# Two banks for the value products of a stick-breaking attention, two for the products woven into it, and row turns inside the next output product

### What does this kernel compute?

```python
z = rms_norm(x, norm_g) @ w_in                  # 1024 -> 3328 columns
sb_o = stick_breaking(q, k, v)                  # 8 heads x 64, strictly causal
win_o = window attention(...)                   # 8 heads x 64, 2 KV heads
mixed = concat(sb_o * silu(sb_gate), win_o * silu(win_gate))
y = x + mixed @ w_out

def stick_breaking(q, k, v, q_pos, k_pos):
    z = einsum('bqhd,bkhd->bhqk', q, k) * HEAD_DIM ** -0.5
    mask = k_pos[None, :] < q_pos[:, None]
    log_keep = where(mask, log_sigmoid(-z), 0.0)
    after = cumsum(log_keep, axis=3, reverse=True) - log_keep
    w = where(mask, exp(log_sigmoid(z) + after), 0.0)
    return einsum('bhqk,bkhd->bqhd', w, v)
```

### What does the change do?

The value products of even heads go to one bank and those of odd heads to another, and a head's first value product waits for the sum of the head two before it. The woven pieces have two banks in place of three: each gate or output product takes the bank that the one before it did not, and a row turn takes the bank that the product around it does not use. The row turn of an output block stands in the middle of the next product (after four of its eight steps) and not behind the next output product or its first half; those of a phase's last block move into the next phase, and only the last turn of all stands alone. The steps are laid out in the slots in this order, and the split of a weight block waits, in slots, for the end of the block three before.

```diff
--- before.py
+++ after.py
@@ -1238,10 +1238,10 @@
 class Piece:
 
 
-    def __init__(self, number, kind, phase, b, m, first, cols, chunk):
-        self.number, self.kind, self.phase, self.b, self.m = number, kind, phase, b, m
+    def __init__(self, kind, phase, b, m, first, cols, chunk):
+        self.kind, self.phase, self.b, self.m = kind, phase, b, m
+        self.inner = None
         self.first, self.cols, self.chunk = first, cols, chunk
-        self.bank, self.turn = number % 3, number // 3
         self.atoms = DT if kind in (GATE, OUT) else 1
         self.cost = 0.00135 * cols if kind in (GATE, OUT) else 0.44
         self.slots = []
@@ -1250,42 +1250,65 @@
         return self.slots[-1]
 
 
+FLOW_BANKS = 2
+
+
 def flow_pieces():
 
 
 
 
-    pieces, chunk = [], 0
+    pieces, steps, chunk, bank = [], [], 0, 0
+    pending, used = [], [0] * FLOW_BANKS
     halves = lambda b: [(0, 272), (272, 272)] if b == 0 else [(0, SB)]
 
     def add(kind, phase, b, m, first=0, cols=0):
-        pieces.append(Piece(len(pieces), kind, phase, b, m, first, cols, chunk))
+        p = Piece(kind, phase, b, m, first, cols, chunk)
+        if pending:
+            p.inner = Piece(*pending.pop(0))
+            pieces.append(p.inner)
+        pieces.append(p)
+        return p
 
     for phase in range(PHASES):
+        mine = []
         if phase < NSB:
             for m in range(DT):
                 for first, cols in halves(phase):
-                    add(GATE, phase, phase, m, first, cols)
+                    mine.append(add(GATE, phase, phase, m, first, cols))
                 chunk += 1
         if phase:
             for m in range(DT):
                 for first, cols in halves(phase - 1):
-                    add(OUT, phase, phase - 1, m, first, cols)
-                    if m and first == 0:
-                        add(ROWS, phase, phase - 1, m - 1)
+                    mine.append(add(OUT, phase, phase - 1, m, first, cols))
+                pending.append((ROWS, phase, phase - 1, m, 0, 0, chunk))
                 chunk += 1
-            add(ROWS, phase, phase - 1, DT - 1)
             if phase == 1:
                 for half in range(2):
-                    add(SROWS, phase, phase - 1, half)
-    for phase, (lo, hi) in FILL_SPAN.items():
-        mine = [p for p in pieces if p.phase == phase]
-        total, done = sum(p.cost * p.atoms for p in mine), 0.0
+                    pending.append((SROWS, phase, phase - 1, half, 0, 0, chunk))
+        order = []
         for p in mine:
-            for _ in range(p.atoms):
-                p.slots.append(lo + int(done * (hi - lo) / total))
-                done += p.cost
-    return pieces
+            order += [(p, nth) for nth in range(DT // 2)] + ([(p.inner, 0)] if p.inner else [])
+            order += [(p, nth) for nth in range(DT // 2, DT)]
+        if phase == NSB:
+            pieces.append(Piece(*pending.pop(0)))
+            order.append((pieces[-1], 0))
+        lo, hi = FILL_SPAN[phase]
+        total, done = sum(p.cost for p, _ in order), 0.0
+        for p, nth in order:
+            p.slots.append(lo + int(done * (hi - lo) / total))
+            done += p.cost
+            if nth == 0:
+                if p.kind in (GATE, OUT):
+                    bank = 1 - bank
+                p.bank = bank if p.kind in (GATE, OUT) else 1 - bank
+                p.turn = used[p.bank]
+                used[p.bank] += 1
+        steps += order
+    assert not pending
+    for number, p in enumerate(pieces):
+        p.number = number
+    return pieces, steps
 
 
 class Flow:
@@ -1310,7 +1333,10 @@
         self.q_in = [sem(f"q_in{e}") for e in range(2)]
         self.k_in = [sem(f"k_in{n}") for n in range(3)]
         self.v_in = [sem(f"v_in{n}") for n in range(3)]
-        self.pieces = flow_pieces()
+        self.pieces, self.steps = flow_pieces()
+        self.at = {}
+        for p, nth in self.steps:
+            self.at.setdefault(p.slots[nth], []).append((p, nth))
         chunks = {}
         for p in self.pieces:
             if p.kind in (GATE, OUT):
@@ -1673,13 +1699,13 @@
         res = [sb(f"c_res{n}", [P, QB, P]) for n in range(RES)]
         score = [ctx.enter_context(nc.psum_tensor(f"c_score{h}", [P, SB], F32)) for h in range(2)]
         turn_ps = [ctx.enter_context(nc.psum_tensor(f"c_turn{h}", [P, SB], F32)) for h in range(2)]
-        o_ps = ctx.enter_context(nc.psum_tensor("c_o", [P, SB], F32))
-        flow_ps = [ctx.enter_context(nc.psum_tensor(f"c_flow{n}", [P, SB], F32)) for n in range(3)]
+        o_ps = [ctx.enter_context(nc.psum_tensor(f"c_o{e}", [P, SB], F32)) for e in range(2)]
+        flow_ps = [ctx.enter_context(nc.psum_tensor(f"c_flow{n}", [P, SB], F32)) for n in range(FLOW_BANKS)]
         scored, keep_ready, take_ready, scanned, weighted = (
             sem("c_" + n) for n in ("scored", "keep_ready", "take_ready", "scanned", "weighted"))
         turned, hi_ready, lo_ready, mixed = (sem("c_" + n) for n in ("turned", "hi_ready", "lo_ready", "mixed"))
         o_lo_out, o_ready, o_stored = sem("c_o_lo_out"), sem("c_o_ready"), [sem("c_o_stored0"), sem("c_o_stored1")]
-        flow_ready, flow_free = sem("c_flow_ready"), [sem(f"c_flow_free{n}") for n in range(3)]
+        flow_ready, flow_free = sem("c_flow_ready"), [sem(f"c_flow_free{n}") for n in range(FLOW_BANKS)]
         sig_ready, gate_stored = sem("c_sig_ready"), [sem("c_gate_stored0"), sem("c_gate_stored1")]
         m_in, gated, m_hi_ready, m_lo_ready = [sem("c_m_in0"), sem("c_m_in1")], sem("c_gated"), sem("c_m_hi"), sem("c_m_lo")
         res_in, y_stored = [sem(f"c_res_in{n}") for n in range(RES)], s.y_stored
@@ -1728,7 +1754,10 @@
 
         def split_slot(j):
 
-            return None if j < 2 else flow.chunks[j - 2].slots[0] + 1
+            if j < 2:
+                return None
+            freed = [p.end() for p in pieces if p.chunk == j - 3 and p.kind in (GATE, OUT)]
+            return max([flow.chunks[j - 2].slots[0] + 1] + freed)
 
         def splits(c):
 
@@ -1891,7 +1920,7 @@
             def finish(u):
                 act.wait_ge(mixed, 4 * u.number + 4)
                 after(act, o_stored[u.e], 16 * (u.head // 2))
-                act.activation(o_sum[u.e][HD:P, :], o_ps[HD:P, :], ACT.Copy).then_inc(o_lo_out, 1)
+                act.activation(o_sum[u.e][HD:P, :], o_ps[u.e][HD:P, :], ACT.Copy).then_inc(o_lo_out, 1)
 
             def split_w_hi(j):
                 if j >= 3:
@@ -1921,7 +1950,7 @@
                 b, j = divmod(n, DT)
                 act.wait_ge(gated, n + 1)
                 if j == 0 and b:
-                    act.wait_ge(flow_ready, [p for p in pieces if p.phase == b and p.kind != GATE][-1].number + 1
+                    act.wait_ge(flow_ready, [p for p in pieces if p.phase == b and p.kind == OUT][-1].number + 1
                                 if b < NSB - 1 else [p for p in gates if p.b == b][-1].number + 1)
                 act.activation(flow.hi[mix_home(b)][:, MIX_ORDER[j], 0:m_cols(b)], o_in[n % 2][:, 0:m_cols(b)],
                                ACT.Copy).then_inc(m_hi_ready, 1)
@@ -1971,7 +2000,7 @@
 
             def finish(u):
                 dve.wait_ge(o_lo_out, u.head + 1)
-                dve.tensor_tensor(o_sum[u.e][0:HD, :], o_ps[0:HD, :], o_sum[u.e][HD:P, :],
+                dve.tensor_tensor(o_sum[u.e][0:HD, :], o_ps[u.e][0:HD, :], o_sum[u.e][HD:P, :],
                                   ALU.add).then_inc(o_ready, 1)
 
             def silu(p):
@@ -2046,12 +2075,12 @@
                 pe.wait_ge(lo_ready, c + 1)
                 if n == 0:
                     if u.diagonal:
-                        after(pe, o_ready, u.head)
+                        after(pe, o_ready, u.head - 1)
                     pe.wait_ge(flow.v_in[u.number % 3], 16 * (u.number // 3 + 1))
                 cols = slice(P * n if u.diagonal else 0, SB)
                 v = flow.v[u.number % 3][:, n, :]
-                pe.matmul(o_ps[:, cols], v, w_hi[n][:, cols], start=(u.diagonal and n == 0), stop=False)
-                pe.matmul(o_ps[:, cols], v, w_lo[n][:, cols], start=False, stop=(u.last and n == QB - 1)).then_inc(mixed, 1)
+                pe.matmul(o_ps[u.e][:, cols], v, w_hi[n][:, cols], start=(u.diagonal and n == 0), stop=False)
+                pe.matmul(o_ps[u.e][:, cols], v, w_lo[n][:, cols], start=False, stop=(u.last and n == QB - 1)).then_inc(mixed, 1)
 
             def flow_atom(p, nth):
 
@@ -2097,13 +2126,11 @@
                     turn(c)
                 if 0 <= c + 8 < SB_SLOTS:
                     front(c + 8)
-                for p in pieces:
-                    for nth, slot in enumerate(p.slots):
-                        if slot == c:
-                            if p.kind in (GATE, OUT):
-                                flow_atom(p, nth)
-                            else:
-                                flow_rows(p)
+                for p, nth in flow.at.get(c, []):
+                    if p.kind in (GATE, OUT):
```

(3 more changed lines are left out.)

### Where does the old version spend its time?

How to read it: one execution, slowest core, us unless ns; L and a number is a source line. 1 busy time by engine, 2 the same in 40 slices (tenths; PEclk the granted TensorE clock), 3 DMA queues, 4 the chain that set the end, 5 groups by cost and what they waited for, 6 DMA issues and landing times.

```text
span 1488.0 us, 23500 instructions
## 1 busy us (share of the span) xinstructions
PE 1378.8 (93%) x7794; PEld 1167.1 (78%) x7794; DVE 1036.6 (70%) x1467; ACT 893.0 (60%) x1927; POOL 582.2 (39%) x481
## 2 busy tenths in 40 slices
PE   4999977999989999889998999999999999999988
PEld 3887766888878878779877998778888777777767
DVE  4666664667667676553678777888878988888931
ACT  5743333545545545343677777778777877777831
POOL 2020000200101101043656554776655776655742
PEclk9999998999999999979999999999999999999999
DMA  7125656554635546386788865765765654445633
GB/s 272 38 100 214 241 180 193 159 144 139 177 111 149 164 138 169 112 258 185 203 234 240 245 188 156 209 197 154 227 175 165 188 175 131 135 122 144 184 117 106
DMA packets 267534, 254.37 MB, mean 171 GB/s; under 512 B 22448, under 2 KB 198184, under 8 KB 266648
## 3 DMA queue, kind: packets, MB, share of 16 engines
q1 hardware_dynamic: 267416, 252.88, 57.2%
HBM read 165.84 MB, written 87.16 MB: 170 GB/s over the span
## 4 chain that ended last, share of the span: by engine, by line
PE 42%; issue 5%; POOL 3%; ACT 3%; DVE 2%; DMA 1%; SPq 0%; POOLq 0%; DVEq 0%; ACTq 0%
PE c_flow L2073 7%; PE c_flow L2074 7%; PE c_flow L2075 6%; PE c_turn L2040 6%; PE c_o L2053 4%; PE c_score L2028 4%; PE c_score L2029 3%; PE c_o L2054 3%; POOL c_weight L1852 2%; ACT cache_k_rows L1881 1%; PE c_flow L2088 1%; ACT f_keep L1878 1%; DMA gateT<-c_part 1%; PE c_score L2031 1%; ACT c_w_hi L1889 1%
## 5 line engine op out<-in xcount | busy, mean ns | idle before, releaser
L1852 POOL TENSOR_TENSOR c_weight<-cache_k_rows,f_kept 128x512 f32<-128x512 f32 (+2 forms) x320 | 306.2, 985 | 73.9 <-PE c_turn L2040 66.7
L1961 DVE TENSOR_TENSOR_SCAN f_kept<-f_keep,f_kept,c_score 128x513 f32<-128x513 f32 x192 | 245.1, 1277 | 38.7 <-ACT cache_k_rows L1881 31.1
L1359 POOL TENSOR_TENSOR f_w_lo<-f_w_raw,f_w_hi 128x1024 fp32r<-128x1024 f32 x64 | 153.5, 2399 | 252.8 <-ACT f_w_hi L1355 252.8
L1889 ACT ACTIVATE c_w_hi<-c_turn 128x512 fp32r<-128x512 f32 (+1 forms) x320 | 171.6, 537 | 104.0 <-PE c_turn L2040 100.7
L1969 DVE TENSOR_TENSOR c_w_lo<-c_turn,c_w_hi 128x512 fp32r<-128x512 f32 (+1 forms) x320 | 191.4, 598 | 56.2 <-ACT c_w_hi L1889 53.2
L1881 ACT ACTIVATE cache_k_rows<-c_score 128x512 f32<-128x512 f32 (+2 forms) x320 | 173.2, 541 | 38.2 <-POOL c_weight L1852 38.0
L104 PE MATMUL b_ps<-XH,w_w_hi 128*128 128x512 f32 (+1 forms) x480 | 178.7, 372 | 0.0
L76 POOL TENSOR_TENSOR w_w_lo<-w_w_raw,w_w_hi 128x1024 fp32r<-128x1024 f32 x18 | 43.4, 2410 | 345.2 <-ACT w_w_hi L71 345.2
L2040 PE MATMUL c_turn<-ident,c_weight 128*128 128x128 f32 x1088 | 172.7, 274 | 4.2 <-POOL c_weight L1852 3.2
L1878 ACT ACTIVATE f_keep<-c_score 128x512 f32<-128x512 f32 (+2 forms) x320 | 171.2, 535 | 7.4 <-PE c_score L2031 3.8
L106 PE MATMUL b_ps<-XH,w_w_lo 128*128 128x512 f32 (+1 forms) x480 | 169.8, 354 | 0.0
(11 more groups left out here) (238 smaller groups left out, 3140.9 us busy)
## 6 DMA issues: line engine op xcount, KB each, us to landing
f_k<-k_parts SPq DMA_DIRECT2D x80, 256.0 KB, 4.3
f_v<-v_parts SPq DMA_DIRECT2D x80, 256.0 KB, 2.7
f_w_raw<-in_w_in SPq DMA_DIRECT2D x32, 512.0 KB, 4.3
f_q<-q_parts SPq DMA_DIRECT2D x64, 256.0 KB, 5.3
f_w_raw<-in_w_out SPq DMA_DIRECT2D x32, 512.0 KB, 4.0
w_w_raw<-in_w_in SPq DMA_DIRECT2D x18, 512.0 KB, 4.7
k_parts<-b_part SPq DMA_DIRECT2D x16, 512.0 KB, 3.1
v_parts<-b_vpart SPq DMA_DIRECT2D x16, 512.0 KB, 3.4
```

The lines of the kernel that those rows point to most:

```text
L1852: pool.tensor_tensor(weight[:, u.number % 2, j, 0:n], take[:, j, 0:n], kept[:, j, 1:n + 1], ALU.mult).then_inc(weighted, 1)
L1889: act.activation(w_hi[n][:, cols], turn_ps[c % 2][:, cols], ACT.Copy).then_inc(hi_ready, 1)
L1961: dve.tensor_tensor_scan(kept[:, j, down], keep[:, c % 2, down], score[c % 2][:, 0:1].to_broadcast([P, n]), above, ALU.mult, ALU.bypass).t ...
```

### How fast was the old version?

| what | value |
|---|---|
| time, median of 3 runs | 1497.9 us (1497.15 to 1500.11) |
| span of the profiled execution | 1488.0 us |
| own time of the profiled execution | not listed apart from the three runs |
| PE (TensorE) busy | 1378.8 us, 93% |
| DVE (VectorE) busy | 1036.6 us, 70% |
| ACT (ScalarE) busy | 893.0 us, 60% |
| POOL (GpSimd) busy | 582.2 us, 39% |
| mean granted TensorE clock | 0.979 |

### What was predicted before the run?

The prediction took TensorE to set the pace where the change acts, and summed 1497.9 - 10 (head waits) + 4 (gate stage) + 1.5 (narrow output products) + 0.5 (tail) = 1494 us, range 1485 to 1503 us.

### What happened to the run time?

The kernel now needs 1.1% less time.

The changed kernel takes 1480.11 us (median of 5 runs, 1476.9 to 1486.11) against 1498.77 us (median of 5, 1497.15 to 1500.11): medians 18.7 us apart. The ratio is put at 0.9885, 95% interval 0.9864 to 0.9906, about 17 us or 1.15% faster. The prediction had 4 us. A later set of runs of the same kernel gave 0.9876 (0.9855 to 0.9897).

A forecast was written before the change was run, and what follows sets the result against it.

The forecast's parts named there:

- TensorE sets the pace there: Where the change acts, TensorE's idle time is small and scattered, so a wait removed or added moves the end.
- the head wait goes: At head changes, banks for even and odd heads remove the first value product's wait, 17.3 us in 21 waits.
- only 60% of the wait comes back, 10 us: Heads: an estimated 60% of the wait, 10 us, is gained; some stalls reappear as waits for scans, splits and weights.
- two woven banks cost 4 us in the gate stage: Gate stage: third and fifth gate products stall for a bank, further gaps can cost clock; 4 us lost.
- the narrow output products, which follow a row turn in the same bank, cost 1.5 us: Phase after the gate stage: eight places where narrow products follow a row turn after half a product may cost 1.5 us.
- the tail costs 0.5 us more: Very end: the last product leaves no row turn to cover its copy, about 0.5 us.
- the kernel could end slower: Gate stage and narrow products: some 9 us of lower-clock stalls, only 5 us of head waits back; 1502 us, slower 0.22.

### Why was the prediction right in kind and wrong in size?

The main cause of the 17 us is the second value bank. It takes away TensorE's wait at each change of heads, in which the first value product of a head stood until VectorE had summed the halves of the head before (the head sum). With everything of the change kept but that bank, the kernel took 1496.4 us, 1.0014 of before (0.9998 to 1.0031); with it, 0.9885 and 0.9876. In the traces the stretch from the first to the last head sum takes 706.4 and 709.7 us in two executions before, 707.7 us with one value bank, and 690.1 and 686.9 us after the change.

Point by point:

- **That TensorE sets the pace there, and that the head wait goes: right.** The wait was listed as 17.3 us in 21 places; in neither trace of the changed kernel does a first product of a head wait.
- **That only 60% of the wait comes back, 10 us: wrong, and this is the step that failed.** The stretch of the heads, from the first to the last head sum, became 16 to 23 us shorter, 19.6 us between the means of the two traces each. The 10 us were 60% of the listed idle time of a single execution, and three things were mis-sized in that.
  First, the profile of before came from a quick execution: a second trace of the same kernel lists 19.7 us for this wait, and the changed kernel with one value bank 21.7 us.
  Second, some of the wait did move, as predicted: with one value bank the other waits of the stretch (scores and turns of TensorE) sum to 9.1 us, and with two to 18.3 and 16.8 us. All waits listed in the stretch sum to 29.4 and 32.5 us in the two traces before and to 18.3 and 16.8 us after, which is 13.4 us less between the means. Some 6 us of the 19.6 are in no list of waits.
  Third, then, the term left out what comes with a long wait beyond its listed idle time, the clock above all. Of the eight places in this stretch where the granted clock falls, in the two traces before and the one with one value bank, six come behind head waits of 2.04 to 3.43 us. Behind one of them, a wait of 2.60 us, the clock is 0.58 over 4 us, and products follow each other after 0.43 us in place of 0.23. Added up over the stretch in windows of 4 us, what the granted clock lacks of full speed is 3.4 us in each trace before, 6.8 us with one value bank, and 1.7 and 0 us after. As a loss of time that is an estimate, and rather a high one, since it takes TensorE as never idle there. Between the kernel with one value bank and the changed kernel, listed waits fall by 12.5 and 14.0 us and the stretch by 17.6 and 20.8 us; the clock, with 5.1 and 6.8 us, can fill that difference. Between before and after it can fill 2.6 of the 6 us; the rest stays open.
  Some of that rest may be idling that the list does not see, because the ends of matmuls are modelled. At one change of heads before, four turns (transposes on TensorE) begin at 1103.89 and are modelled to last 0.60 us, so the product at 1105.09 is booked with 0.60 us of idling; but where nothing waits, the matmul behind four such turns begins 0.35 us after the first of them (1476.99 and 1477.34). The wait thus cost 1105.09 - 1104.24 = 0.85 us, an estimated 0.25 us more than the list says. What this adds up to over all waits is not shown.
- **That two woven banks cost 4 us in the gate stage: about right.** The stage, from the first gate product to the first head sum, grew from 80.7 and 80.8 us to 87.2 and 83.9 us. In all traces with three banks in this stage (the two before, before with the head wait taken away, and the changed kernel with a third bank lent to this stage) it takes 80.7 to 83.2 us, in all with two (the two of the changed kernel, the one with one value bank, the changed kernel with the head sum read from SBUF) 83.9 to 88.2 us; the means are 4.2 us apart. The third and the fifth product wait as foretold (2.40 and 2.41 us in one trace), a third wait of 2.09 us follows, and the granted clock is down behind them (0.58 and 0.62 over 4 us). With the third bank lent the kernel took 0.9848 of before. That points the same way, but the intervals overlap, so it is not shown that the loss of this stage reaches the end.
- **That the narrow output products, which follow a row turn in the same bank, cost 1.5 us: no sign of it.** In neither trace of the changed kernel is an output product listed as waiting for its bank.
- **That the tail costs 0.5 us more, because the last product leaves no row turn to cover its copy: not contradicted.** The last turn does wait longer for its copy (0.78 us, before 0.34), yet the tail, from the last head sum to the end, is about 1 us shorter. That goes with the clock and not with the order of the work: the tail took 57.6 and 57.7 us at a granted clock of 0.96 after the change, and 58.6 and 58.7 us at 0.94 before. With one value bank, and with the third bank lent, the work of the tail is that of the changed kernel, and at 0.94 it took 58.9 us.
- **That the kernel could end slower, with 9 us of bank stalls and only 5 us of the head waits back: did not come.** With one value bank the two woven banks and the moved turns cost 2 us in all, and the interval leaves room for none.

By the means of two traces each: heads -19.6, gate stage +4.8, tail -1.0 and a start 1.2 us earlier, which lies ahead of the change, sum to the 17.0 us between the mean spans (1490.25 and 1473.25 us). So the miss is in the gain. The costs, 6 us in the forecast, came out as 4.8 us in the gate stage and, with one value bank, as some 2 us in the time.

The Trainium skill, "Perfetto Trace Analysis", section "Tensor Engine Instruction (MATMUL, LD_WEIGHTS)", says that the end of a TensorE instruction is estimated from its size and not observed. The trace agrees: four turns booked for 0.60 us let the next matmul start after 0.35 us.

### What carries over to other kernels?

A long wait of the engine that sets the pace can cost more than its listed idle time: look at the granted clock behind it, and compare the spacing of starts with a place where nothing waits. If a product must wait until another engine has emptied its accumulator, weigh a second bank for it against a bank that only cushions work with slack elsewhere; the place where the cushion was really used (here the dense gate stage) is found by the line that waits for the bank. And take a wait's size from more than one execution.

### What did the runs show that was not expected?

The same VectorE sum of 64 x 512 took 682 to 685 ns in every execution with one operand in PSUM, and 686 to 2341 ns (medians 1195 and 1258) with both in SBUF. In the kernel of before with the sum read from SBUF, one of these sums takes 1.30 us and starts while GpSimd works through three products:

```profile
1193.43 4.10 POOL L1853 TENSOR_TENSOR c_weight<-cache_k_rows,f_kept 128x512 f32<-128x512 f32 x3
...
1193.77 1.30 DVE L1975 TENSOR_TENSOR c_o_sum<-dist,c_o_sum 64x512 f32<-64x512 f32 x1 [0.60 <-ACT c_o_sum L1895]
```

In that run the four sums beside which GpSimd does nothing take 686 to 689 ns (those at 757.8, 813.2, 867.5 and 1429.3). In the kernel of before, with one operand in PSUM, the sum takes 682 to 684 ns also where GpSimd works all the while. In the changed kernel the reading from SBUF cost 15.6 us (1491.1 against 1475.5 us on the same chip): half a microsecond for each of 32 heads. The Trainium skill, "SBUF — State Buffer", section "Who interferes with whom", says that a VectorE instruction with two SBUF inputs contends with a GpSimd instruction that reads SBUF, and that one with at most one SBUF input does not, outside the modes that use two ports. The trace agrees: of the two forms of the sum only the one with two SBUF inputs is drawn out. An experiment that moves an operand from PSUM to SBUF is therefore not neutral, even where it only stands in for something.
